# Moving the products with the low weight parts to the end of each unit of matmuls

## The edit

In `product`, where it is called without `job` and without `bank_order`, and in `product_tok`, the unit starts when its high weights are there. It makes the two products with high weights for all k-tiles, waits for the low weights, and then makes the third product for all k-tiles. Number, shapes and operands of the matmuls stay; PSUM sums the same terms in another order. `product_two`, the half units, and `product` with `job` or `bank_order` keep their order and their wait. The call with `inside=turn_dsa` runs that function ahead of the first matmul of the last k-tile, which is now the 25th of the 48 and was the 37th.

```diff
-            def start_unit(n):
-                pe.wait_ge(lo_w, n + 1)
+            def start_unit(n, weights=None):
+                pe.wait_ge(weights or lo_w, n + 1)
...
-                start_unit(n)
+                start_unit(n, hi_w if job is None and not bank_order else None)
...
                 steps = [(kt, nt, i) for kt, nt in order for i in range(3)]
                 if job is not None:
                     steps = [(kt, nt, i) for kt, nt in order for i in (0, 2)] + [(kt, nt, 1) for kt, nt in order]
+                elif not bank_order:
+                    steps = [(kt, nt, i) for kt, nt in order for i in (0, 1)] + [(kt, nt, 2) for kt, nt in order]
                 parts, started = ((wh, hi), (wh, lo), (wl, hi)), set()
...
+                    if job is None and not bank_order and (kt, nt, i) == (0, 0, 2):
+                        pe.wait_ge(lo_w, n + 1)
...
             def product_tok(n, hi, lo):
-                start_unit(n)
+                start_unit(n, hi_w)
...
                 for kt in range(KT):
                     for tt in range(TT):
-                        for i, (a, b) in enumerate(((hi, wh), (lo, wh), (hi, wl))):
-                            last = mm(lin[lin_bank[n]][:, tt * T:tt * T + T], a[:, kt, tt * P:tt * P + P], b[:, kt, :],
-                                      kt == 0 and tt == 0 and i == 0, kt == KT - 1 and i == 2)
+                        for a in (hi, lo):
+                            mm(lin[lin_bank[n]][:, tt * T:tt * T + T], a[:, kt, tt * P:tt * P + P], wh[:, kt, :],
+                               kt == 0 and tt == 0 and a is hi, False)
+                pe.wait_ge(lo_w, n + 1)
+                for kt in range(KT):
+                    for tt in range(TT):
+                        last = mm(lin[lin_bank[n]][:, tt * T:tt * T + T], hi[:, kt, tt * P:tt * P + P], wl[:, kt, :],
+                                  False, kt == KT - 1)
                 last.then_inc(unit_done, 1)
```

## What the kernel has to compute

```python
# first block
proj = h @ w_in                      # attention inputs and gates
merged = (sigmoid(gate_fox) * (y_fox @ w_branch_fox)
          + sigmoid(gate_dsa) * (y_dsa @ w_branch_dsa))
x = x + gate1 * (merged @ w_out)
x = x + gate2 * (square(relu(h2 @ w_mlp1)) @ w_mlp2)
# second block, two layers
proj = h @ a_w_in                    # or b_w_q; keys and values by w_kv, w_mem_kv
x = x + concatenate([main, mo]) @ w_o[l]
x = x + square(relu(rmsnorm(x) @ w_up[l])) @ w_down[l]
```

## Baseline

| what | value |
|---|---|
| median of 3 runs | 1072.98 us (1072.64 to 1075.01) |
| the profiled execution's own time | 1073.11 us |
| its span in the profile | 1071.3 us |
| TensorE matmuls (PE) | busy 1038.9 us, 97%, 8492 of them |
| TensorE weight loads (PEld) | busy 1010.2 us, 94% |
| VectorE (DVE) | busy 644.5 us, 60% |
| ScalarE (ACT) | busy 546.2 us, 51% |
| GpSimd (POOL) | busy 357.5 us, 33% |
| low weights, line 1871 | 158 of them, mean 2431 ns, 383.7 us in all |
| high weights, line 1290 | 158 of them, mean 1909 ns, 301.5 us in all |

### Its profile

How to read it: one execution, slowest core, us unless ns; L and a number is a source line. 1 busy time by engine, 2 the same in 40 slices (tenths; PEclk the granted TensorE clock), 3 DMA queues, 4 the chain that set the end, 5 groups by cost and what they waited for, 6 DMA issues and landing times.

```text
span 1071.3 us, 19685 instructions
## 1 busy us (share of the span) xinstructions
PE 1038.9 (97%) x8492; PEld 1010.2 (94%) x8492; DVE 644.5 (60%) x838; ACT 546.2 (51%) x768; POOL 357.5 (33%) x188
## 2 busy tenths in 40 slices
PE   2999999999999999999999999999999999999998
PEld 1799999999999999999999999999898899999998
DVE  5967667676755454657865454445857676444444
ACT  2477867744656534474354444343754545443431
POOL 4029369240464442430202342221433213242231
PEclk9999999999999999999999999999999999999999
DMA  9988596636486555543556555566533146555531
GB/s 329 313 267 252 171 295 236 194 122 197 155 288 225 188 169 195 168 147 119 166 183 203 167 188 189 167 207 193 145 110 116 46 147 204 195 175 183 186 130 40
DMA packets 169859, 197.37 MB, mean 184 GB/s; under 512 B 5379, under 2 KB 137900, under 8 KB 169644
## 3 DMA queue, kind: packets, MB, share of 16 engines
q1 hardware_dynamic: 169772, 196.11, 56.3%
HBM read 195.03 MB, written 1.06 MB: 183 GB/s over the span
## 4 chain that ended last, share of the span: by engine, by line
PE 89%; DVE 4%; ACT 3%; DMA 1%; POOL 1%; issue 1%; SPq 0%; DVEq 0%; ACTq 0%; POOLq 0%
PE bank L517 88%; DVE w_lo L1871 2%; DMA xT<-in_x 1%; ACT w_hi L1290 1%; ACT ada_raw L1280 1%; POOL u_lo L1687 1%; PE bank L763 1%; DMA ada_raw<-in_w_ada 0%; ACT head_bias L1592 0%; ACT h_hi L1386 0%; PE bank L731 0%; POOL qk L1732 0%; DVE fresh L2199 0%; DVE head_bias L2458 0%; DVE head_bias L2435 0%
## 5 line engine op out<-in xcount | busy, mean ns | idle before, releaser
L1871 DVE TENSOR_TENSOR w_lo<-w_raw,w_hi 128x2048 fp32r<-128x2048 f32 x158 | 383.7, 2431 | 235.1 <-ACT w_hi L1290 234.0
L1290 ACT ACTIVATE w_hi<-w_raw 128x2048 fp32r<-128x2048 f32 x158 | 301.5, 1909 | 147.0 <-PE bank L517 139.9
L517 PE MATMUL bank<-h_hi,w_hi 128*128 128x256 f32 x1328 | 371.4, 287 | 1.8 <-DVE w_lo L1871 1.3
L517 PE MATMUL bank<-h_hi,w_lo 128*128 128x256 f32 x1328 | 366.4, 283 | 0.0
L517 PE MATMUL bank<-h_lo,w_hi 128*128 128x256 f32 x1328 | 345.3, 283 | 0.0
L517 PE MATMUL bank<-u_hi,w_hi 128*128 128x256 f32 x1040 | 293.5, 285 | 2.7 <-DVE w_lo L1871 1.7
L517 PE MATMUL bank<-u_hi,w_lo 128*128 128x256 f32 x1040 | 290.8, 283 | 0.0
L517 PE MATMUL bank<-u_lo,w_hi 128*128 128x256 f32 x1040 | 281.6, 283 | 0.8 <-POOL u_lo L1687 0.8
L1687 POOL TENSOR_TENSOR u_lo<-fresh,u_hi 128x512 fp32r<-128x512 f32 x60 | 145.7, 2431 | 400.7 <-ACT u_hi L1301 400.6
L517 PEld LDWEIGHTS bank<-h_hi,w_hi 128*128 128x128 f32 x1328 | 253.5, 192 | 7.4 <-issue 4.3
L517 PEld LDWEIGHTS bank<-h_hi,w_lo 128*128 128x128 f32 x1328 | 253.6, 192 | 0.0
(11 more groups left out here) (264 smaller groups left out, 960.0 us busy)
## 6 DMA issues: line engine op xcount, KB each, us to landing
w_raw<-in_w_mlp SPq DMA_DIRECT2D x32, 1024.0 KB, 5.3
w_raw<-in_w_up SPq DMA_DIRECT2D x32, 1024.0 KB, 5.4
w_raw<-in_w_down SPq DMA_DIRECT2D x32, 1024.0 KB, 5.1
w_raw<-in_w_in SPq DMA_DIRECT2D x21, 1024.0 KB, 6.3
ada_raw<-in_w_ada SPq DMA_DIRECT2D x19, 1024.0 KB, 7.7
w_raw<-in_a_w_in SPq DMA_DIRECT2D x10, 1024.0 KB, 5.4
w_raw<-in_w_o SPq DMA_DIRECT2D x8, 1024.0 KB, 5.2
w_raw<-in_w_out SPq DMA_DIRECT2D x4, 1024.0 KB, 5.3
```

The source lines that it names most:

```text
L517: return pe.matmul(dst, lhsT, rhs, start=start, stop=stop, skip_group_check=True)
L1290: act.activation(w_hi[:, n % PARTS_RING, :], w_raw[:, slot_of[n], :], ACT.Copy).then_inc(hi_w, 1)
L1871: dve.tensor_tensor(w_lo[:, n % PARTS_RING, :], w_raw[:, slot_of[n], :], w_hi[:, n % PARTS_RING, :].bitcast(F32), ALU.subtract).then_inc(l ...
```

## A guess before measuring

TensorE, its matmuls busy for 97% of the span, was taken to bound the kernel. From 1072.98 us, 1.94 us of standstills and 0.1 to 0.3 us for restarts were subtracted, giving about 1070.9 us, range 1069.2 to 1073.0.

## On the chip

Run time stayed within half a per cent, down by 0.38%.

| | before | after |
|---|---|---|
| median of 8 runs | 1073.25 us (1072.64 to 1075.01) | 1069.49 us (1069.03 to 1071.43) |
| ratio, with 95% interval | | 0.9962 (0.9953 to 0.9971) |
| span of the profiled execution | 1071.3 us | 1068.2 us |
| matmuls (PE) | 8492, busy 1038.9 us | 8492, busy 1038.7 us |

The kernel became faster by 0.38%, 3.8 us by the medians, and the interval reaches from 3.1 to 5.0 us. TensorE's busy time is the same to 0.2 us: nothing was computed faster, time in which TensorE stood still went away.

A forecast was written before the change was run, and what follows sets the result against it.

The forecast's parts named there:

- the kind of the gain, and that it lasts: Whole span: only TensorE's standstills for low weights, 3.2 us in five waits, can be won back; the gain survives to the end.
- which unit stands at 49.14 us: The wait at 49.14 us was taken for the first unit's, which keeps its wait, so it was not counted.
- what a standstill costs: Restarting an idle array, with its late successors, adds perhaps 0.1 us a place to the idle time, about 0.3 us in all.
- the three places that were counted: Waits ahead of plain units at 163.40, 290.35 and 876.16 us: 0.26 + 1.34 + 0.34 = 1.94 us to be gained.
- every later stage move with TensorE: Behind the closed waits, stages between the matmuls start from TensorE's own results, so they move with it; nothing else on the chain.
- The prediction's rival: Extra wait in some 110 units stops weight loads running ahead, 0.03 us each, 3.3 us, ending at 1074.3 us; slower: 0.08.
- the earlier transposes: Inside a branch unit they come 12 matmuls earlier, but what they feed waits for GpSimd, so nothing was counted.

## Afterwards

### Why the prediction was too small

The prediction was 1070.9 us with a range of 1069.2 to 1073.0 us; the median of 1069.49 us lies in the range, but the gain of 3.8 us is nearly twice the 2.1 us forecast, and the chances put "within 0.2%" level with "faster".

**Main cause of the outcome.** TensorE is busy for 97% of the span, and four plain units (those that `product` and `product_tok` make whole, which got the new order) stood still for their low weights, 0.99 + 0.26 + 1.34 + 0.34 = 2.93 us of idle time by the timeline. With the early start in these four units alone the work from the first unit to VectorE's last residual addition took 3.58 us less than before; with the early start in all plain units but these four it took 0.06 us less, and the kernel 1072.92 us against 1072.95 us. The full change has 3.70 us. Most of the 0.12 us between them is a fifth unit: it follows the longest standstill and, once that is closed, would lose 0.20 us on its own low weights.

**Right: the kind of the gain, and that it lasts.** The prediction said that only standstills for low weights can be won back and that the win reaches the end. Counted from the first matmul of the first unit, TensorE's lead over the kernel before grows at each of the four places, to 1.25, 1.75, 3.31 and 3.92 us. Of this 3.70 us reach the end; only 0.23 us behind the last place are given back.

**The step that failed: which unit stands at 49.14 us.** The prediction took the standstill of 0.99 us there for the first unit's, which keeps its wait, and left it out. The first unit's first matmul is at 42.15 us; at 49.14 it is done, and the second unit begins, a plain one. The chain of waits of the kernel before said so: its 48 matmuls from 49.14 on are followed by the two transposes of line 855, which the program puts behind the second unit.

```profile
49.14 6.02 PE bank L517 x48
55.16 0.22 PE bank L855 x2
```

With the second unit alone put back the kernel took 1070.40 us (the full change 1069.49 us), and between the first unit and the last addition its trace shows 1.12 us more than the full change; closing this gap was worth 1.1 to 1.25 us, a third of the gain.

**A term mis-sized: what a standstill costs.** To the idle time shown the prediction added perhaps 0.1 us a place, and in its sum 0.1 to 0.3 us for three. It is about 0.25 us a place. The timeline before, at the longest one:

```profile
288.73 0.28 PE L517 MATMUL bank<-h_hi,w_lo 128*128 128x256 f32 x1
290.35 0.36 PE L517 MATMUL bank<-u_hi,w_hi 128*128 128x256 f32 x1 [1.34 <-DVE w_lo L1871]
290.54 0.28 PE L517 MATMUL bank<-u_lo,w_hi 128*128 128x256 f32 x1
```

The idle time is counted from the modelled end of the last matmul, 0.28 us after its start, while the next would have started 0.12 us after it: 0.16 us are hidden there. And the second matmul behind a standstill follows at 0.19 to 0.22 us in place of 0.12 us. From 288.73 to 290.35 is 1.62 us; 1.62 - 0.12 + 0.07 = 1.57 us, and TensorE's lead grew by 1.56 us there. For the three places that were counted the gain at the end was 0.50 + 1.56 + 0.39 = 2.45 us where 2.1 was forecast. With the second unit that makes the 3.70 us.

**Missed: another wait behind the last place.** The prediction let every later stage move with TensorE. At 876.16 the lead grew by 0.60 us as this sum gives, but 72 matmuls later TensorE waited for a residual addition of VectorE, which had not moved with it, and 0.23 us went back. Of this gap 0.39 us reached the end.

**Right: no cost of the extra wait.** The prediction's rival was that the wait for low weights in the middle of each plain unit costs 0.03 us in some 110 units, a price that no row gave, and 1074.3 us in all. With the new order and both waits but no early start the kernel took 1073.26 us against 1072.95 us, ratio 1.0006 (0.9997 to 1.0015). A stretch of 1716 matmuls with 30 such waits took 205.07 us against 205.08 us, where 0.03 us a wait would add 0.9 us.

**Right: nothing from the earlier transposes.** In one unit, that of the branch weights, transposes stand between the matmuls and moved forward by 12 of them, for which the prediction counted nothing. They begin 1.4 us sooner in their unit, and TensorE's wait for the activations' low parts behind them is 0.61 us, before 0.60 us.

Why does a standstill on TensorE need a new order in the program? The Trainium skill, in "TensorE: Matmul & The Clock Gate", section "Step-by-step: what each phase is for", says that matmuls stay in program order and that only weight loads are pulled ahead. The traces agree: before, no matmul runs between the one at 288.73 and the one at 290.35, though the high weights had been ready since 286.12 us (the rounding began at 284.21 us and took 1.91 us).

### What to carry to other kernels

Where one engine is busy for 97% of the span, list its standstills by place, and find for each which piece of the program begins there, from what comes before and behind it in the timeline; a wait that is left out because it was put down to the wrong piece is missing from the sum. Price a standstill of a pipelined engine from start to start, less the ordinary distance, not by the idle time shown: waits shorter than a matmul's shown length do not appear there at all. A closed gap also brings what follows nearer to its own operands, so look one unit further. And when a product is split into parts that become ready one after the other, put those that need the late part last: the reordering itself was free here, and four of the 112 plain units brought nearly the whole gain.

### What the runs showed of the hardware

**The start varies by up to 1.1 us between executions.** In the six profiled executions, one of each kernel, the first unit began at 41.66 to 42.72 us. Eight matmuls that stand ahead of the first unit, the same in all kernels, took 4.99 us before, 5.58 us after, and 4.44 us in the kernel with the second unit put back. Behind that point three kernels agree within 0.06 us over 1026 us: the one before, the one with the change in all plain units but the four, and the one with the new order but no early start. For a change of 3 us the distance between two fixed points told more than the spans did. TensorE's timeline of the kernel after, and then of the kernel with the second unit put back:

```profile
24.22 5.58 PE L517 MATMUL bank<-w_raw,vec 128*1 128x512 f32 x8
```

```profile
23.94 4.44 PE L517 MATMUL bank<-w_raw,vec 128*1 128x512 f32 x8
```

**A subtraction of VectorE waits until the GpSimd instruction that is running has ended.** Of the 158 subtractions for low weights before, 134 took 2.28 to 2.30 us, all 77 without any GpSimd work beside them among these. The other 24 took 2.35 to 6.67 us. Each of the 24 began while GpSimd ran an elementwise instruction, and each ended 2.15 us after that one instruction did (2.147 to 2.154 us). The one that TensorE stood still for at 290.35 is among them. GpSimd and VectorE of the kernel before:

```profile
285.64 2.42 POOL L1719 TENSOR_TENSOR ada_raw<-ada_raw 128x1024 f32<-128x1024 f32 x1
...
288.13 3.22 POOL L1719 TENSOR_TENSOR ada_raw<-ada_raw 128x512 f32<-128x512 f32 x1
```

```profile
286.15 4.06 DVE L1871 TENSOR_TENSOR w_lo<-w_raw,w_hi 128x2048 fp32r<-128x2048 f32 x1 [2.51 <-ACT w_hi L1290]
```

GpSimd's first instruction ends at 288.06 us and the subtraction at 290.21 us. The second one runs beside it for 2.07 us and does not slow it, but itself takes 3.22 us, where the same form took 1.27 us at 106.81 us with no subtraction beside it. So the two engines take turns here instead of sharing. Nine more subtractions began beside a GpSimd instruction without being held measurably: five in its last 0.04 to 0.06 us, four beside small ones of line 1694.

For the matmuls this means that with an undisturbed subtraction of 2.29 us the low weights would, by an estimate from these rows, have been ready at 288.44 us, before TensorE needed them at 288.85 us. The subtraction ahead of 163.40 was held too (6.67 us from 156.67 on). Moving GpSimd's work away might have closed these two gaps as well; no run tried it. The Trainium skill, in "GPSIMD Engine Reference", section "Key points", says that GpSimd shares its SBUF interfaces with VectorE and contends with VectorE instructions of two SBUF inputs. The subtraction has two such inputs, and the durations here agree.
